# A block forward pass on one core: weight sums issued in whole groups on GpSimd, sums of a quad formed one step earlier on VectorE and ScalarE, and the spare split buffer moved by one block

## The chip, the cores and the metric

The kernel runs on one core of one Trainium2 chip. The metric is device microseconds of one execution: 1268.21 us, median of 3 runs (1267.97 to 1269.29). The profiled execution is the one of 1267.97 us; its trace spans 1266.2 us.

## The reference

One input of 512 tokens by 1024 features passes two blocks in float32. Cut to what matters:

```python
def first_block(x, ...):
    h = rms_norm(x, g_pre_mix)
    x = x + rms_norm(chunk_relpos_attention(h, w_qkv, w_o, rel_bias), g_post_mix)
    h = rms_norm(x, g_pre_ffn)
    return x + rms_norm((silu(h @ w_gate) * (h @ w_up)) @ w_down, g_post_ffn)

def hybrid_layer(x, ...):
    proj = rms_norm_2(x, norm_g) @ w_in            # 13 slices of features and 4 x 1024 gates
    y = (spatial gating, latent attention with top-k keys, gated convolution, forgetting attention)
    merged = sum(sigmoid(gates[n]) * (y[n] @ w_branch[n]) for n in range(4))
    return x + merged @ w_out                      # then a final rms_norm_2
```

## The kernel before

Everything is a stream of weight blocks of 128 x 2048 numbers (1 MiB). Each block is loaded into a raw tile, rounded by ScalarE to `w_hi` (`split_parts` of ScalarE, L820), and VectorE writes what is left, `w_lo = w_raw - w_hi` (`split_parts` of VectorE, L1408). TensorE multiplies three times for every tile (hi by hi, hi by lo, lo by hi: `product`, L2237 to L2239). "Split" is this pair of steps. Two pairs of buffers take turns for the splits (`split_at`, RING = 2), and a third, spare pair is used by one block only.

Three parts of the kernel use a 7-product scheme in the place of 8 products (2 by 2 blocks):

- gate and up projection: five *quads*, q = 0 to 4 (`up_quad`). A quad has seven products, in order on x11, t1, x21, t2, t3, t4, x22. The t's are sums of quarters of x: VectorE makes one (`up_form`, L1654 and L1656), ScalarE rounds it (`round_up_form`, L1017), VectorE splits it (`split_up_form`, L1683), in quad 0 alone. Of the weight blocks, four are loaded and three are sums: sum 1 and sum 4 are made in SBUF by an adding DMA of GpSimd (`add_up_weights`, L760) and sum 2 and the difference by VectorE (`sum_2` L1739, `sum_3` L1746). Sum 4 of a quad belongs to its seventh product. Products 1, 4, 5 and 6 share one pair of PSUM banks; product 6 starts when `up_add` (L1724) has read the bank.
- the down projection: three groups (`down0` to `down2`) of seven products, `split_left` (L1701) and `make_left` (L1717) make its left operands.
- the gates of two branches (`quad0`, `quad1`).

For the last two the summed weight blocks are made in DRAM (`sum_dram`) by GpSimd: five *groups*, numbered 0 to 4 as just listed, each with eight DMAs of 1 MiB (`sums_of_weights`). `begin` copies (L715), `add` adds to what is there (L718). Six of the eight are a chain, each needing the one before; two, for the "pair" sum, are a chain of their own.

All engines run lists in an order fixed by the program. An instruction waits for counters (semaphores) and everything behind it on that engine waits too. This is so on GpSimd too, where a DMA that must wait holds all that follows. Helpers that are written as generators (`split_parts`, `weight_sums`) are stepped from several places of the list, `step(g, n)`.

## Time and profile before

| what | value |
|---|---|
| median of 3 runs | 1268.21 us |
| the profiled execution | 1267.97 us, of which the trace spans 1266.2 us |
| TensorE busy | 1251.6 us (99%) |
| VectorE / ScalarE / GpSimd busy | 829.2 / 624.9 / 62.3 us |
| DMA queue of GpSimd | 52.43 MB, 17.9% of the 16 engines |

Busy time of TensorE is counted with matmuls that overlap: the starts of two in a row, not their lengths, tell its pace. Where TensorE waits, its row in a timeline carries the idle time and what ended it. A timeline row is: start in us, duration in us, engine, line, operation, output<-input, shapes, count of merged instructions, and idle time before it with its releaser.

### The profile page before, as it was taken

How to read it: one execution, taken by the hardware profiler on the slowest of the kernel's cores; microseconds unless marked ns; L12 is line 12 of the kernel's file. 1: busy time of each engine (PE TensorE's matmuls, PEld its weight loads, DVE VectorE, ACT ScalarE, POOL GpSimd, SP SyncE). 2: the span in 40 equal slices, each digit the busy share in tenths (PEclk: the TensorE clock that was granted, in tenths of full speed). 3: DMA queues.
4: the chain of work that ended last, by engine and by line, in shares of the span. 5: the costliest groups of instructions: out<-in, count | busy, mean ns of one | idle time of the engine just before them, and what ended most of it. 6: DMA issues, size and time to landing. Idle time of an engine off the chain costs nothing.

```text
span 1266.2 us, 18385 instructions
## 1 busy us (share of the span) xinstructions
PE 1251.6 (99%) x7031; PEld 1077.7 (85%) x7031; DVE 829.2 (65%) x1479; ACT 624.9 (49%) x1169; POOL 62.3 (5%) x103
## 2 busy tenths in 40 slices
PE   9999999999999999999999999999999999999998
PEld 7888777899999998887888888888878788999986
DVE  5377775788676588788565677764545534975664
ACT  5466665544445455655643333653344633453633
POOL 1000000100000000000200000000000000000000
PEclk9999999999999999999999999999999999999999
DMA  7268988258567855564525887023211122353531
GB/s 250 100 178 247 254 217 230 71 196 253 146 194 223 217 161 197 185 223 171 188 74 153 254 251 223 34 88 111 101 67 67 59 77 98 135 215 113 187 133 67
DMA packets 35223, 202.86 MB, mean 160 GB/s; under 512 B 4536, under 2 KB 5820, under 8 KB 13376
## 3 DMA queue, kind: packets, MB, share of 16 engines
q1 hardware_dynamic: 24792, 144.34, 31.9%
q0 software_dynamic: 7200, 52.43, 17.9%
q10 hardware_dynamic: 3144, 4.92, 1.2%
q8 instruction: 56, 0.92, 0.3%
q14 instruction: 31, 0.25, 0.1%
HBM read 193.28 MB, written 46.15 MB: 189 GB/s over the span
## 4 chain that ended last, share of the span: by engine, by line
PE 92%; DVE 4%; issue 2%; ACT 1%; DMA 0%; POOL 0%; ACTq 0%; SPq 0%; POOLq 0%; DVEq 0%
PE bank L2237 23%; PE bank L2239 23%; PE bank L2238 23%; PE sc L2414 3%; PE sc L2237 3%; PE sc L2239 3%; PE sc L2238 3%; PE tp L2423 2%; PE ob L2480 1%; PE ob L2438 1%; DVE w_lo L1408 1%; PE bank L2345 1%; PE bank L2355 1%; PE bank L2364 1%; DMA w_raw<-in_weights 0%
## 5 line engine op out<-in xcount | busy, mean ns | idle before, releaser
L1408 DVE TENSOR_TENSOR w_lo<-w_raw,w_hi 128x512 fp32r<-128x512 f32 (+1 forms) x389 | 283.7, 774 | 159.0 <-ACT w_hi L820 158.1
L2237 PE MATMUL bank<-xT_hi,w_hi 128*128 128x512 f32 (+1 forms) x960 | 350.6, 365 | 2.7 <-issue 2.5
L2239 PE MATMUL bank<-xT_hi,w_lo 128*128 128x512 f32 (+1 forms) x960 | 339.1, 353 | 0.0
L2238 PE MATMUL bank<-xT_lo,w_hi 128*128 128x512 f32 (+1 forms) x960 | 338.6, 353 | 0.0
L820 ACT ACTIVATE w_hi<-w_raw 128x512 fp32r<-128x512 f32 (+1 forms) x389 | 247.8, 693 | 137.0 <-PE bank L2239 103.9
L2237 PEld LDWEIGHTS bank<-xT_hi,w_hi 128*128 128x128 f32 x960 | 181.8, 189 | 29.9 <-issue 7.5
L2239 PEld LDWEIGHTS bank<-xT_hi,w_lo 128*128 128x128 f32 x960 | 181.6, 189 | 25.7
L2238 PEld LDWEIGHTS bank<-xT_lo,w_hi 128*128 128x128 f32 x960 | 182.0, 190 | 22.4 <-issue 1.2
L2237 PE MATMUL bank<-act_hi,w_hi 128*128 128x256 f32 (+1 forms) x288 | 95.4, 331 | 0.1
L2239 PE MATMUL bank<-act_hi,w_lo 128*128 128x256 f32 (+1 forms) x288 | 95.1, 330 | 0.0
L2238 PE MATMUL bank<-act_lo,w_hi 128*128 128x256 f32 (+1 forms) x288 | 95.1, 330 | 0.0
L829 ACT ACTIVATE arena<-bank 128x512 f32<-128x512 f32 x52 | 30.6, 597 | 107.2 <-PE bank L2239 102.2
L2237 PE MATMUL bank<-w_hi,act_hi 128*128 128x512 f32 (+1 forms) x196 | 76.3, 389 | 0.3 <-DVE act_f L1804 0.2
L2238 PE MATMUL bank<-w_lo,act_hi 128*128 128x512 f32 (+1 forms) x196 | 74.7, 381 | 0.0
L2239 PE MATMUL bank<-w_hi,act_lo 128*128 128x512 f32 (+1 forms) x196 | 74.7, 381 | 0.0
L2237 PE MATMUL bank<-w_hi,xT_hi 128*128 128x512 f32 (+1 forms) x168 | 62.0, 369 | 0.8 <-DVE w_lo L1408 0.7
L2239 PE MATMUL bank<-w_hi,xT_lo 128*128 128x512 f32 (+1 forms) x168 | 61.7, 367 | 0.0
L2238 PE MATMUL bank<-w_lo,xT_hi 128*128 128x512 f32 (+1 forms) x168 | 61.7, 367 | 0.0
L2237 PEld LDWEIGHTS bank<-act_hi,w_hi 128*128 128x128 f32 x288 | 54.7, 190 | 5.3 <-DVE w_lo L1408 0.3
L2239 PEld LDWEIGHTS bank<-act_hi,w_lo 128*128 128x128 f32 x288 | 54.7, 190 | 5.0
L2238 PEld LDWEIGHTS bank<-act_lo,w_hi 128*128 128x128 f32 x288 | 54.7, 190 | 4.9
L893 ACT ACTIVATE arena<-arena,negmax 128x128 f32<-128x128 f32 (+1 forms) x96 | 53.4, 557 | 10.8 <-DVE negmax L1537 4.6
(313 smaller groups left out, 2144.8 us busy)
## 6 DMA issues: line engine op xcount, KB each, us to landing
w_raw<-in_weights SPq DMA_DIRECT2D x89, 1024.0 KB, 5.0
sum_dram<-in_weights POOLq DMA_DIRECT2D x30, 1024.0 KB, 9.0
w_raw<-sum_dram SPq DMA_DIRECT2D x20, 1024.0 KB, 4.8
sum_dram<-sum_dram POOLq DMA_DIRECT2D x10, 1024.0 KB, 7.7
arena<-in_weights SPq DMA_DIRECT2D x7, 1024.0 KB, 9.9
act_f<-in_weights POOLq DMA_DIRECT2D x6, 1024.0 KB, 10.2
arena<-in_weights POOLq DMA_DIRECT2D x4, 1024.0 KB, 11.2
act_lo<-act_lo SPq DMA_DIRECT2D x24, 128.0 KB, 4.4
```

The costliest lines, as they stand in the source:

```text
L820: nc.scalar.activation(w_hi[SPLIT_AT[b]][:, cols], w_raw[SLOT[b]][:, cols], ACT.Copy)\
L829: nc.scalar.activation(dst, bank[e % 4][:, :], func).then_inc(bank_free[e % 4], 1)
L893: nc.scalar.activation(s_ring[:, u % 4, 0:nk], s_ring[:, u % 4, 0:nk], ACT.Exp, bias=negmax[:, u % 4:u % 4 + 1], scale=-1.0 if u < U_FOX e ...
L1408: nc.vector.tensor_tensor(w_lo[SPLIT_AT[b]][:, cols], w_raw[SLOT[b]][:, cols], w_hi[SPLIT_AT[b]][:, cols].bitcast(F32), ALU.subtract).then ...
L2237: nc.tensor.matmul(ps, hi_l, hi_r, start=first, stop=False, skip_group_check=onto)
L2238: nc.tensor.matmul(ps, hi_l, lo_r, start=False, stop=False, skip_group_check=onto)
L2239: return nc.tensor.matmul(ps, lo_l, hi_r, start=False, stop=last, skip_group_check=onto)
L2345: nc.tensor.matmul(bank[t][:, :], xT_hi[:, KW * i + k, tok], w_hi[i][:, part_columns(k)], start=t not in begun, stop=False)
L2355: nc.tensor.matmul(bank[t][:, :], xT_lo[:, KW * i + k, tok], w_hi[i][:, part_columns(k)], start=False, stop=False)
L2364: last = nc.tensor.matmul(bank[t][:, :], xT_hi[:, KW * i + k, tok], w_lo[i][:, part_columns(k)], start=False, stop=i == 1 and k == KW - 1)
L2414: last = nc.tensor.matmul(sc[i % 2][:, 0:P * (t + 1)], q, k, start=n == 0, stop=n == len(score_parts) - 1)
L2423: last = nc.tensor.transpose(tp[:, P * j:P * j + P], s_ring[:, u % 4, P * j:P * j + P], ident[:, :])
```

## The change

Four edits:

1. `split_at`: the spare pair of split buffers is used by the first block of `a_v` in the place of the last block of the down projection, and the blocks in turn behind it shift accordingly.
2. `sums_of_weights`: the first DMA of the pair is issued before the third one of the chain, the second before the fifth. Six steps in the place of eight. Groups 0 and 1 are stepped through where they were; group 2 is issued whole in quad 0, groups 3 and 4 whole at the end of GpSimd's list. Before, each quad took two steps.
3. Quad 0 on VectorE and ScalarE: t3 is made before the split of product 3's block, t4 before the split of product 5's block, and each is split one block later. In quad 4 `make_left("s2", 0)` goes ahead of the second `up_add`.
4. In the down projection the split of the last left operand goes ahead of `down_add(5, ...)`.

```diff
-        early = FIRST["a_v"] - 1
-        split_at[b] = RING if b == early else (b - (b > early)) % RING
+        split_at[b] = RING if b == FIRST["a_v"] else (b - (b > FIRST["a_v"])) % RING
...
                 if k:
                     pool.wait_ge(chain, 16 * 6 * k)
-                    pool.wait_ge(pair_, 16 * 2 * k)
                 begin(s1, a1, chain)
                 yield
                 pool.wait_ge(chain, 16 * (6 * k + 1))
                 add(s1, a2, chain)
                 yield
+                if k:
+                    pool.wait_ge(pair_, 16 * 2 * k)
+                begin(pair_sum, p1, pair_)
                 pool.wait_ge(chain, 16 * (6 * k + 2))
                 begin(s2, sum_dram[s1, :, :], chain)
                 yield
                 pool.wait_ge(chain, 16 * (6 * k + 3))
                 add(s2, a3, chain)
                 yield
-                pool.wait_ge(chain, 16 * (6 * k + 4))
-                begin(pair_sum, p1, pair_)
-                yield
                 pool.wait_ge(pair_, 16 * (2 * k + 1))
                 add(pair_sum, p2, pair_)
-                yield
-                pool.wait_ge(pair_, 16 * (2 * k + 2))
+                pool.wait_ge(chain, 16 * (6 * k + 4))
                 begin(s4, sum_dram[s2, :, :], chain)
...
-            weight_sums = sums_of_groups(range(len(GROUPS)))
+            def add_weights(groups):
+                step(sums_of_groups(groups), 6 * len(groups))
 
             pool.wait_ge(sc_ready, SUMS_FROM)
-            step(weight_sums, 8 * 2)
+            add_weights(range(2))
...
                 if q < UP_QUADS - 1:
                     first_sum(q + 1)
-                step(weight_sums, 2)
+                if q == 0:
+                    add_weights(range(2, N_DOWN))
...
-            step(weight_sums, 8 * len(GROUPS))
+            add_weights(range(N_DOWN, len(GROUPS)))
...
                 up_out(q, 0, kept(p1))
                 split(up + 2)
-                if q:
+                if q == 0:
+                    round_up_form("t3")
+                else:
                     act.wait_ge(hidden_done, 2 * q)
                 up_out(q, 1, kept(p5))
                 split(up + 3)
                 if q == 0:
-                    round_up_form("t3")
+                    round_up_form("t4")
...
                 split(up + 5)
-                if q == 0:
-                    round_up_form("t4")
...
                 sum_2(q)
+                if q == 0:
+                    up_form("t3")
                 split(up + 2)
                 sum_3(q)
+                if q == 0:
+                    split_up_form("t3")
                 split(up + 3)
                 if q == 0:
-                    up_form("t3")
-                    split_up_form("t3")
+                    up_form("t4")
                 if last:
                     split_left(0, 0)
                 split(up + 4)
+                up_add(q, 2, p1, 0, 0)
                 if q == 0:
-                    up_form("t4")
-                else:
-                    up_add(q, 2, p1, 0, 0)
+                    split_up_form("t4")
                 if last:
                     make_left("s1", 0)
                 split(up + 5)
-                if q == 0:
-                    split_up_form("t4")
-                    up_add(q, 2, p1, 0, 0)
                 if last:
                     split_left(0, 1)
+                    make_left("s2", 0)
                 up_add(q, 4, p5, 2, 2)
                 split(up + 6)
                 if last:
-                    make_left("s2", 0)
                     split_left(0, 2)
...
                 if n == 18:
                     down_add(5, p5, 2)
-                    split_left(6, 2)
...
-                if n < 17:
+                if j < PRODUCTS - 1:
                     split_left(j + 1, b)
```

ScalarE's list moves with VectorE's: `round_up_form("t3")` from behind the split of product 4's block to ahead of `up_out(q, 1, ...)`, `round_up_form("t4")` from behind the split of product 6's block to ahead of that of product 5's.

GpSimd's list in quads 0 and 1 before. `act_f<-in_weights` and `arena<-in_weights` are sums in SBUF (sum 4 of quad 0, sum 1 of quad 1, then sum 4 of quad 1, sum 1 of quad 2), `sum_dram` is group 2:

```order
L760 DMA act_f<-in_weights 128x2048 [waits w_split,up_summed]
L760 DMA arena<-in_weights 128x2048 [waits w_loaded4]
L715 DMA sum_dram<-in_weights 128x2048 [waits pair_summed,chain_summed]
L718 DMA sum_dram<-in_weights 128x2048 [waits chain_summed]
L760 DMA arena<-in_weights 128x2048 [waits w_split,up_summed]
L760 DMA act_f<-in_weights 128x2048 [waits w_loaded3]
L715 DMA sum_dram<-sum_dram 128x2048 [waits chain_summed]
L718 DMA sum_dram<-in_weights 128x2048 [waits chain_summed]
```

The same stretch after (the lines have numbers lower by one or two):

```order
L758 DMA act_f<-in_weights 128x2048 [waits w_split,up_summed]
L758 DMA arena<-in_weights 128x2048 [waits w_loaded4]
L714 DMA sum_dram<-in_weights 128x2048 [waits chain_summed]
L717 DMA sum_dram<-in_weights 128x2048 [waits chain_summed]
L714 DMA sum_dram<-in_weights 128x2048 [waits pair_summed]
L714 DMA sum_dram<-sum_dram 128x2048 [waits chain_summed]
L717 DMA sum_dram<-in_weights 128x2048 [waits chain_summed]
L717 DMA sum_dram<-in_weights 128x2048 [waits pair_summed]
L714 DMA sum_dram<-sum_dram 128x2048 [waits chain_summed]
L717 DMA sum_dram<-in_weights 128x2048 [waits chain_summed]
L758 DMA arena<-in_weights 128x2048 [waits w_split,up_summed]
L758 DMA act_f<-in_weights 128x2048 [waits w_loaded3]
```

Between the pair of `L760` rows of quad 0 and that of quad 1 there were two DMAs of group 2, and now there are all eight; the lists of quads 2 to 4 hold no `sum_dram` rows any more.

VectorE's list in quad 0 before, from sum 2 to the split of product 6's block (`w_lo<-` rows are splits of weight blocks, `arena<-xT_hi` begins t3, `SCALAR_TENSOR_TENSOR` begins t4, `act_lo<-arena` and `xT_lo<-arena` split them, `act_f<-act_f,bank` is `up_add`):

```order
L1739 TENSOR_TENSOR act_f<-act_f,w_raw 128x2048 [waits w_split]
L1408 TENSOR_TENSOR w_lo<-w_raw,w_hi 128x1024 [waits w_rounded] x2
L1746 TENSOR_TENSOR w_raw<-act_f,arena 128x2048 [waits w_loaded2,up_summed]
L1408 TENSOR_TENSOR w_lo<-act_f,w_hi 128x1024 [waits w_rounded] x2
L1656 TENSOR_TENSOR arena<-xT_hi 128x1024
L1656 TENSOR_TENSOR arena<-arena,xT_lo 128x1024 [waits up_step] x2
L1683 TENSOR_TENSOR act_lo<-arena,act_hi 128x1024 [waits up_rounded,up_made]
L1408 TENSOR_TENSOR w_lo<-w_raw,w_hi 128x1024 [waits w_rounded] x2
L1654 SCALAR_TENSOR_TENSOR arena<-arena,xT_hi 128x1024
```

And after:

```order
L1738 TENSOR_TENSOR act_f<-act_f,w_raw 128x2048 [waits w_split]
L1655 TENSOR_TENSOR arena<-xT_hi 128x1024
L1655 TENSOR_TENSOR arena<-arena,xT_lo 128x1024 [waits up_step] x2
L1407 TENSOR_TENSOR w_lo<-w_raw,w_hi 128x1024 [waits w_rounded,up_made]
L1407 TENSOR_TENSOR w_lo<-w_raw,w_hi 128x1024 [waits w_rounded]
L1745 TENSOR_TENSOR w_raw<-act_f,arena 128x2048 [waits w_loaded2,up_summed]
L1682 TENSOR_TENSOR act_lo<-arena,act_hi 128x1024 [waits up_rounded]
L1407 TENSOR_TENSOR w_lo<-act_f,w_hi 128x1024 [waits w_rounded] x2
L1653 SCALAR_TENSOR_TENSOR arena<-arena,xT_hi 128x1024
L1655 TENSOR_TENSOR arena<-arena,xT_lo 128x1024 [waits up_step]
L1407 TENSOR_TENSOR w_lo<-w_raw,w_hi 128x1024 [waits w_rounded,up_made]
```

The three instructions of t3 moved past two block splits (products 3 and 4) and the difference, and t4's two instructions past the split of product 5's block.

## Rows read from the trace of the kernel before

**Rows 1.** The page: busy time by engine, and the chain's share by engine.

```profile
PE 1251.6 (99%) x7031; PEld 1077.7 (85%) x7031; DVE 829.2 (65%) x1479; ACT 624.9 (49%) x1169; POOL 62.3 (5%) x103
...
PE 92%; DVE 4%; issue 2%; ACT 1%; DMA 0%; POOL 0%; ACTq 0%; SPq 0%; POOLq 0%; DVEq 0%
```

**Rows 2.** Windows: stretch, length, busy per engine, granted clock, DMA share, GB/s.

```profile
80.00:226.00 146.00, 146.00 (x792) 114.71 (x791) 101.89 (x307) 97.96 (x254) 11.52 (x16) 1.00 0.82 226
...
280.00:310.00 30.00, 27.37 (x226) 26.94 (x225) 26.91 (x24) 14.79 (x18) 2.73 (x4) 1.00 0.73 213
340.00:480.00 140.00, 139.88 (x1162) 139.49 (x1161) 96.38 (x93) 70.06 (x83) 9.37 (x12) 1.00 0.72 198
```

**Rows 3.** TensorE's timeline: products 3 and 6 of quad 0, product 7 of quad 1.

```profile
285.18 0.28 PE L2237 MATMUL bank<-xT_hi,w_hi 128*128 128x256 f32 x1
...
305.60 0.36 PE L2237 MATMUL bank<-xT_hi,w_hi 128*128 128x256 f32 x1 [2.53 <-issue]
...
351.74 0.28 PE L2237 MATMUL sc<-xT_hi,w_hi 128*128 128x256 f32 x1
```

**Rows 4.** VectorE's timeline in quad 0.

```profile
280.19 2.28 DVE L1739 TENSOR_TENSOR act_f<-act_f,w_raw 128x2048 f32<-128x2048 f32 x1
282.39 2.35 DVE L1408 TENSOR_TENSOR w_lo<-w_raw,w_hi 128x1024 fp32r<-128x1024 f32 x2
...
287.02 2.36 DVE L1408 TENSOR_TENSOR w_lo<-act_f,w_hi 128x1024 fp32r<-128x1024 f32 x2
289.30 1.22 DVE L1656 TENSOR_TENSOR arena<-xT_hi 128x1024 f32<-128x1024 f32 x1
290.55 2.48 DVE L1656 TENSOR_TENSOR arena<-arena,xT_lo 128x1024 f32<-128x1024 f32 x2
```

**Rows 5.** GpSimd's timeline in quads 0, 1 and 4.

```profile
289.93 0.86 POOL L760 DMA_DIRECT2D act_f<-in_weights  x1 [33.44 <-DVE w_lo L1408]
...
309.57 0.84 POOL L718 DMA_DIRECT2D sum_dram<-in_weights  x1 [17.34 <-DMA sum_dram<-in_weights]
333.46 0.89 POOL L760 DMA_DIRECT2D arena<-in_weights  x1 [23.05 <-DVE w_lo L1408]
...
454.42 0.87 POOL L760 DMA_DIRECT2D act_f<-in_weights  x1 [18.28 <-DVE w_lo L1408]
...
468.42 0.84 POOL L718 DMA_DIRECT2D sum_dram<-in_weights  x1 [12.57 <-DMA sum_dram<-in_weights]
```

**Rows 6.** ScalarE's timeline: the rounding of product 7's block in quad 1.

```profile
346.26 2.01 ACT L820 ACTIVATE w_hi<-arena 128x1024 fp32r<-128x1024 f32 x2 [3.35 <-PE bank L2239]
```

**Rows 7.** Lines L715 (copies), then L718 (additions): from issue to landing.

```profile
DMA to landing us min/median/max: 5.0/7.5/20.3
...
DMA to landing us min/median/max: 8.5/9.1/10.9
```

**Rows 8.** TensorE's timeline: the last block of the down projection.

```profile
581.19 0.62 PE L2237 MATMUL bank<-act_hi 128*128 128x512 f32 x1 [1.94 <-DVE arena_r L1408]
```

**Rows 9.** Window just behind it (columns as in rows 2).

```profile
582.00:583.00 1.00, 1.00 (x4) 0.77 (x3) 0.56 (x1) 1.00 (x3) 0.34 (x1) 0.50 0.90 123
```

**Rows 10.** GpSimd and SyncE: last groups' DMAs go on; first load of their sums.

```profile
679.47 0.59 POOL L715 DMA_DIRECT2D sum_dram<-sum_dram  x1
...
1076.27 0.33 SPq L580 DMA_DIRECT2D w_raw<-sum_dram  x1
```

**Rows 11.** VectorE's and TensorE's timelines: product 6 of quad 4.

```profile
466.44 1.45 DVE L1724 TENSOR_TENSOR act_f<-act_f,bank 128x512 f32<-128x512 f32 x2
...
467.22 0.36 PE L2237 MATMUL bank<-xT_hi,w_hi 128*128 128x256 f32 x1
```

**Rows 12.** VectorE's timeline: the addition ahead of the last down product.

```profile
569.06 1.32 DVE L1804 TENSOR_TENSOR act_f<-act_f,bank 128x512 f32<-128x512 f32 x2
```

**Rows 13.** ScalarE's and TensorE's timelines: the block behind `a_v`.

```profile
611.74 2.20 ACT L820 ACTIVATE w_hi<-w_raw 128x512 fp32r<-128x512 f32 x4 [1.12 <-PE bank L2304]
...
615.05 0.33 PE L2237 MATMUL bank<-w_hi,xT_hi 128*128 128x200 f32 x1 [0.69 <-DVE w_lo L1408]
```

## The prediction

> **What bounds the kernel now.** I read the page first: TensorE is busy 1251.6 of 1266.2 us and is 92% of the chain that ended last [rows 1]. So the time is TensorE's instruction list plus the places where it stands still, and every edit here is priced by what it does to those places. The windows by stage come next: from 340 to 480 us TensorE idles 0.12 us in all, while 280 to 310 loses 2.63 us [rows 2]. A stop anywhere in the gate/up stage therefore reaches the end undiminished; nothing behind it has slack to take it back. Then the timelines of the engines at each place that the diff touches, and last GpSimd's, which is busy 5% but whose idle time is waiting inside its own list.
>
> I call the seven products of a quad 1 to 7. One takes (351.74 - 305.60)/8 = 5.77 us [rows 3], 48 matmuls 0.12 us apart. In quad 0 product 3 starts at 285.18, product 6 at 305.60 after 2.53 us idle, and product 7 of quad 1 at 351.74.
>
> **Part 1: VectorE's order in quad 0.** The sum t3 (three instructions, 1.25 us apart by 289.30 to 290.55 [rows 4]) moves ahead of the split of product 3's block. After a sum of 2.2 us (280.19 to 282.39) that split now starts at 282.39 + 3.75 = 286.14. Halves take 1.22 and 1.14 us, so the first is ready at 287.36 and TensorE, ready at 285.18, starts at 287.44: 2.26 us of new standstill, and 0.42 more for the second half (the first carries 0.72 us of matmuls). Product 3 ends at 293.6. VectorE goes on: difference 2.2, t3's rest 1.15, product 4's split 2.3 (done 294.1, instead of 287.02 + 2.36 = 289.4 now), t4's two instructions to 296.5, ScalarE rounds t4 (1.05) and only then product 5's block, VectorE splits that by 300.0 and 301.2. Product 5 was ready at 299.4, so it loses 1.1 and ends at 306.3. The addition that frees product 6's bank now has its own slot behind t4's split and product 6's split: first bank at 306.4. Product 6 starts at 306.5 instead of 305.60: **+0.9**. The wait of 2.5 us that the edit aims at does vanish, but its length comes back in front of products 3 and 5. Cover gone, the bound on the bad side is the 2.68 that it adds at product 3 alone with nothing returned; on the good side the 2.53 us idle are saved and nothing is lost. I take +0.9, between them, as each step of it has its own row.
>
> **Part 2: where the weight sums stand on GpSimd.** This is the large term. Now each quad takes two steps of group 2. A triple of DMAs goes out (block sum of this quad, first sum of the next, one step), and only the last step waits: 17.34 us behind the triple [rows 5]. In the changed list all eight DMAs of group 2 stand between quad 0's and quad 1's block sums, five of them a chain, and GpSimd waits at each link before it can reach quad 1's block sum. What needs that block is product 7 of quad 1: ScalarE rounds it at 346.26, after a wait for TensorE and not for the DMA [rows 6]. From its issue at 333.46 that is 12.8 us, little more than one landing.
>
> The chain, from rows. Quad 0's block sum is issued when product 4's split is done, 294.1 + 0.55 = 294.7 (now 289.93). The triple ahead of the first addition takes 309.57 - 289.93 = 19.6 [rows 5]. An addition lands after 8.5 to 10.9, median 9.1, a copy after 5.0 at best, median 7.5 [rows 7]. Two in the queue, an addition and a copy, take 468.42 - 454.42 = 14.0 [rows 5]; the third costs 5.6 more by the triple. Link by link: (a) triple, 19.6; (b) addition, pair copy behind it, then the second copy, which queues behind the pair copy: 18.5 (17 to 20); (c) addition, pair addition, copy: 19 (17 to 22); (d) last addition, then quad 1's block sum behind it: 14 (13 to 16). Landing L = 294.7 + 71.1 = 365.8. Bounds from both sides: with every step at its shortest and nothing queued behind another, 19.6 + 2 x (8.5 + 5.0) + 9.1 = 55.7 gives 350.4; all at the longest (22, 20, 22, 16) gives 374.7.
>
> From landing to product 7: half a rounding and half a split, 1.17 + 1.22 + 0.16 (handing over) = 2.55, and 0.42 for the second half. Product 7 would start at 351.74 + 0.9 = 352.6 undisturbed. Standstill = 365.8 + 2.97 - 352.6 = **+16.2** (0.8 to 25). Below nothing it can't go: the only thing it could return is a shorter queue in quads 2 to 4, where TensorE does not wait at all [rows 2]. After such an idle the clock falls: after 1.94 us idle at the end of the down projection [rows 8] TensorE worked at 0.50 of its clock [rows 9], so 1.2 and not 2.4 GHz, with 512-column matmuls about 0.43 instead of 0.23 us apart for eight of them: **+1.6**. Between 0 and 3, since 2.53 us of idle in quad 0 [rows 3] brought no fall.
>
> The other groups are covered. Groups 0 and 1 get one more DMA in flight beside attention, where TensorE is busy 146.00 of 146 us [rows 2] although 226 GB/s move. Groups 3 and 4 start afresh behind the last mask, at 679.47: 16 DMAs of at most 10.9 end by 854, and the first load that reads a sum of theirs is issued at 1076.27 [rows 10]. 0 each.
>
> The Trainium skill, "DMA: Bandwidth & Descriptors", section "Anatomy of one DMA - SWDGE (gpsimd) path", fits 2.0 us plus the bytes by 436 GB/s, by which a 1 MiB step is an estimated 4.4 us. The trace does not agree: 9.1 for an addition [rows 7]. By the page's figure the five links end about 22 us after 294.7 and the block sum lands near 326, well ahead of 346; it is the third rival.
>
> **Part 3: quad 4.** A sum of 1.14 us (the pitch of such an instruction) moves ahead of the addition that frees product 6's bank. VectorE comes to that addition at 466.44 and TensorE starts at 467.22 right behind it, so it is on the path [rows 11]: **+1.1**. It would be 0 if VectorE had been idle before it, and 1.2 is the whole instruction.
>
> **Part 4: the end of the down projection.** The split of the last left operand moves ahead of the addition at 569.06 [rows 12], which the last product's bank waits for: 0.87 later there. But at 581.19 TensorE waits 1.94 us [rows 8] for a split whose chain through VectorE and ScalarE keeps its length, so this is absorbed: 0, with -1.6 possible if the shorter idle keeps the clock up. The spare buffer now goes to the first block of a_v. The block behind a_v's two, cwf, then takes the place of a down block and no longer waits until a_v's first block is used up: ScalarE's 1.12 us wait for TensorE at 611.74 goes, and with it the gap at 615.05 (TensorE 0.84 late, 0.69 of it idle) [rows 13]. The split would be ready at 614.0, needed at 614.2: **-0.8** (-0.8 to 0).
>
> **The sum.** 0.9 + 16.2 + 1.6 + 1.1 - 0.8 = +19.0. It goes on the profiled execution's own 1267.97 (the median is 1268.21): **1287**.
>
> **Rivals.** (1) *The queue is worse than two and three at a time*: five additions of 9.1 and three copies of 7.5 served strictly one by one behind the triple. Then L is 294.7 + 19.6 + 68 = 382, standstill 33, total 1304. For it: the contention with the loads; against it: an addition and a copy took 14.0 together, not 16.6. 9%.
> (2) *Faster*: product 6's wait in quad 0 goes and nothing comes back. One place, one price: -2.5, with -0.8 from part 4, 1264.7. It decides if product 3's split is still ready by 285.18, so if t3's three instructions fit before it; VectorE has no gap there [rows 4], and part 2 would have to cost nothing. 3%.
> (3) *The chain is short enough*: DMA steps of half their measured length, block sum landed by 346. Total 1267.97 + 0.9 + 1.1 - 0.8 = 1269.2. Against it: the least sum of rows gives 350, though with a standstill of under 1 us. 5%.
> (4) *The change does not move the sums as it reads*, since a wait is already met and GpSimd passes: for a chain, each link waits for the DMA before, so no. 1%, about 1269.
>
> **How the numbers follow.** Forecast 82%, its own range 1277 to 1295. Faster by over 0.2% (2.5 us, about what a measurement of this kernel can tell): 3%; within: 6%; slower 91%. The range, 1277 to 1297, holds nearly all of the forecast's case and stops short of the rivals on either side (1304, and 1269 and below), which hold 18%; it is drawn 2 us towards the first of them.
>
> **What would show it.** GpSimd's timeline: eight issues between quad 0's and quad 1's block sum, the latter near 351 to 356. TensorE: one idle of 14 to 18 us near 352 before product 7 of quad 1, at granted clock 0.5 behind it; 2.3 us of idle near 285. No gap at 615. It is wrong in size if the sum's landing is not 358 to 374, and in kind if product 7 of quad 1 starts without waiting.

## The result: 1287.7 us, 1.6% slower, and the profile after

The changed kernel took 1287.7 us (median of 4 runs, 1285.9 to 1293.2) beside 1268.75 for the kernel before on the same chip (4 runs, 1267.97 to 1269.89). The ratio is 1.0155, with a 95% interval of 1.0125 to 1.0187: about 20 us more, between 16 and 24. The forecast was 1287. The mechanism that was to carry it, GpSimd's list held by the chain of group 2, is there. Under the total, though, one step was wrong and one term was too small, by 2.3 us each; that the total fits all the same is partly luck.

The profiled execution took 1291.09 us, 3.4 above the median, and spans 1289.3. Its terms are therefore measured against its own sum, 1289.3 - 1266.2 = 23.1. I aligned the matmuls of the two traces in order. The *shift* of a matmul is its start after minus its start before; a place that costs time is a place where the shift grows. (The changed kernel's line numbers are one to three lower: products L2234 to L2236, VectorE's split L1407, copies L714, additions L717, sums in SBUF L758.)

| where | shift before it, behind it | grows by | forecast |
|---|---|---|---|
| first 20 us | 0, +0.3 | +0.3 | - |
| attention, 115 to 206 us | +0.3, +2.6 | **+2.3** | 0 |
| quad 0, products 3 to 6 | +2.6, +3.4 | +0.8 | +0.9 |
| quad 1, product 7: standstill | +3.4, +21.9 | **+18.5** | +16.2 |
| the clock behind it | +21.9, +23.7 | +1.8 | +1.6 |
| quad 4, product 6 | +23.7, +24.9 | +1.1 | +1.1 |
| end of the down projection | +24.9, +24.0 | -0.8 | 0 |
| the block behind `a_v`'s | +24.0, +23.2 | -0.8 | -0.8 |
| the rest | | -0.1 | - |

TensorE's timeline of the changed kernel shows the new standstills (start, duration, engine, line, operation, output<-input, shapes, count, and in brackets the idle time ahead with what ended it). Three of its pieces are copied, 123 to 179, 290 to 303 and 373 to 493 us:

```profile
123.19 0.33 PE L2411 MATMUL sc<-act_lo,act_hi 128*128 128x128 f32 x1 [1.40 <-DMA act_hi<-act_hi]
...
178.66 0.33 PE L2411 MATMUL sc<-act_lo,act_hi 128*128 128x128 f32 x1 [0.32 <-DMA act_hi<-act_hi]
...
290.19 0.36 PE L2234 MATMUL bank<-xT_hi,w_hi 128*128 128x256 f32 x1 [2.26 <-DVE w_lo L1407]
...
302.75 0.35 PE L2234 MATMUL bank<-act_hi,w_hi 128*128 128x256 f32 x1 [0.47 <-ACT act_f L1043]
...
373.64 0.55 PE L2234 MATMUL sc<-xT_hi,w_hi 128*128 128x256 f32 x1 [18.32 <-ACT arena L1043]
...
492.08 0.36 PE L2234 MATMUL bank<-xT_hi,w_hi 128*128 128x256 f32 x1 [1.26 <-issue]
```

The first two rows are of attention, where the kernel before had no idle at all [rows 2]. 290.19 answers to product 3 of [rows 3], 373.64 to its product 7, 492.08 to product 6 of [rows 11]. The 18.32 us carry the label "ACT arena", which is a read-out and not the cause. ScalarE's timeline says which wait ended last: the rounding of that block (in the kernel before a wait for TensorE, [rows 6]) now waits for the DMA that adds the block sum.

```profile
371.11 2.00 ACT L819 ACTIVATE w_hi<-arena 128x1024 fp32r<-128x1024 f32 x2 [24.77 <-DMA arena<-in_weights]
```

And GpSimd's timeline shows why this DMA is late. Beside [rows 5]:

```profile
297.34 0.86 POOL L758 DMA_DIRECT2D act_f<-in_weights  x1 [38.27 <-DVE w_lo L1407]
297.89 1.19 POOL L758 DMA_DIRECT2D arena<-in_weights  x1
298.44 1.20 POOL L714 DMA_DIRECT2D sum_dram<-in_weights  x1
317.66 0.84 POOL L717 DMA_DIRECT2D sum_dram<-in_weights  x1 [18.02 <-DMA sum_dram<-in_weights]
318.19 0.83 POOL L714 DMA_DIRECT2D sum_dram<-in_weights  x1
327.76 0.54 POOL L714 DMA_DIRECT2D sum_dram<-sum_dram  x1 [8.73 <-DMA sum_dram<-in_weights]
336.20 1.67 POOL L717 DMA_DIRECT2D sum_dram<-in_weights  x2 [7.90 <-DMA sum_dram<-sum_dram]
344.85 0.54 POOL L714 DMA_DIRECT2D sum_dram<-sum_dram  x1 [6.98 <-DMA sum_dram<-in_weights]
357.45 0.80 POOL L717 DMA_DIRECT2D sum_dram<-in_weights  x1 [12.05 <-DMA sum_dram<-sum_dram]
357.98 1.17 POOL L758 DMA_DIRECT2D arena<-in_weights  x1
```

The last row is quad 1's block sum. Its operand was ready near 337 (333.46 in [rows 5], plus the shift of 3.4); GpSimd reached it at 357.98, behind eight DMAs of group 2 and five waits of 7 to 18 us.

Two windows (columns as in [rows 2]) complete this: TensorE's granted clock behind the standstill, and behind the shorter idle at the end of the down projection.

```profile
373.60:378.20 4.60, 4.56 (x23) 4.59 (x24) 4.35 (x5) 3.32 (x4) 0.00 (x0) 0.56 0.86 242
606.00:611.00 5.00, 5.00 (x23) 4.12 (x24) 4.27 (x10) 2.10 (x5) 0.55 (x1) 1.00 0.62 213
```

The first is almost wholly at 1.2 GHz (0.5), the second wholly at 2.4, where the kernel before had 0.50 [rows 9].

### The profile page after: what moved, and what is told of

It is laid out like the page before. It is cut to its first block, busy times and chain, and to the rows that moved or that the text cites. A ratio compares the mean times of both kernels' runs of the same rounds, so it can differ in the third digit from the quotient of the medians.

```text
span 1289.3 us, 18379 instructions
## 1 busy us (share of the span) xinstructions
PE 1252.8 (97%) x7031; PEld 1078.9 (84%) x7031; DVE 830.4 (64%) x1479; ACT 624.8 (48%) x1169; POOL 62.0 (5%) x103
## 4 chain that ended last, share of the span: by engine, by line
PE 82%; DMA 6%; DVE 5%; issue 3%; ACT 2%; POOL 1%; ACTq 0%; SPq 0%; DVEq 0%; POOLq 0%
PE bank L2234 21%; PE bank L2236 20%; PE bank L2235 20%; DMA sum_dram<-in_weights 3%; PE sc L2411 3%; PE sc L2234 3%; PE sc L2235 2%; PE sc L2236 2%; PE tp L2420 2%; DMA act_hi<-act_hi 2%; PE ob L2435 1%; DVE w_lo L1407 1%; PE ob L2477 1%; DMA arena<-in_weights 1%; ACT w_hi L819 1%
## 5 line engine op out<-in xcount | busy, mean ns | idle before, releaser
L1407 DVE TENSOR_TENSOR w_lo<-w_raw,w_hi 128x512 fp32r<-128x512 f32 (+1 forms) x387 | 284.0, 779 | 162.8 <-ACT w_hi L819 161.9
L2234 PE MATMUL bank<-xT_hi,w_hi 128*128 128x512 f32 (+1 forms) x960 | 350.8, 365 | 3.7 <-DVE w_lo L1407 2.3
L2236 PE MATMUL bank<-xT_hi,w_lo 128*128 128x512 f32 (+1 forms) x960 | 339.0, 353 | 0.0
L2234 PEld LDWEIGHTS bank<-xT_hi,w_hi 128*128 128x128 f32 x960 | 181.8, 189 | 31.2 <-issue 8.4
L2236 PEld LDWEIGHTS bank<-xT_hi,w_lo 128*128 128x128 f32 x960 | 181.6, 189 | 25.6
L2234 PE MATMUL bank<-act_hi,w_hi 128*128 128x256 f32 (+1 forms) x288 | 95.4, 331 | 0.5 <-ACT act_f L1043 0.5
L2236 PE MATMUL bank<-act_hi,w_lo 128*128 128x256 f32 (+1 forms) x288 | 95.1, 330 | 0.0
L2234 PE MATMUL bank<-w_hi,act_hi 128*128 128x512 f32 (+1 forms) x202 | 78.9, 390 | 2.3 <-DVE w_lo L1407 1.1
L2236 PE MATMUL bank<-w_hi,act_lo 128*128 128x512 f32 (+1 forms) x202 | 77.1, 382 | 0.0
L2234 PEld LDWEIGHTS bank<-act_hi,w_hi 128*128 128x128 f32 x288 | 54.7, 190 | 5.8 <-issue 0.6
L2234 PE MATMUL sc<-xT_hi,w_hi 128*128 128x256 f32 x144 | 41.7, 289 | 18.3 <-ACT arena L1043 18.3
L2236 PEld LDWEIGHTS bank<-act_hi,w_lo 128*128 128x128 f32 x288 | 54.7, 190 | 5.0
L2234 PE MATMUL bank<-w_hi,xT_hi 128*128 128x512 f32 (+1 forms) x156 | 57.2, 367 | 0.1
L2236 PE MATMUL bank<-w_hi,xT_lo 128*128 128x512 f32 (+1 forms) x156 | 57.1, 366 | 0.0
```

The costliest lines, as they stand in the source:

```text
L1407: nc.vector.tensor_tensor(w_lo[SPLIT_AT[b]][:, cols], w_raw[SLOT[b]][:, cols], w_hi[SPLIT_AT[b]][:, cols].bitcast(F32), ALU.subtract).then ...
L2234: nc.tensor.matmul(ps, hi_l, hi_r, start=first, stop=False, skip_group_check=onto)
L2236: return nc.tensor.matmul(ps, lo_l, hi_r, start=False, stop=last, skip_group_check=onto)
```

## The experiments

Ratios are to the kernel before on the same chip, with 95% intervals; 0.001 is 1.3 us. Where a term is smaller than an interval, the verdict comes from the aligned trace.

| kernel | median us | before | ratio (interval) |
|---|---|---|---|
| changed, group 2 two steps per quad | 1271.11 | 1269.53 | 1.0015 (1.0005 to 1.0025) |
| changed, group 2 four steps, then two | 1270.17 | 1269.53 | 1.0009 (0.9999 to 1.0019) |
| changed, weight sums wholly as before | 1269.39 | 1269.53 | 0.9998 (0.9988 to 1.0007) |
| before, group 2 in old order whole in quad 0 | 1292.01 | 1269.53 | 1.0177 (1.0155 to 1.0199) |
| before, pair overlapped in groups 0 and 1 | 1271.02 | 1269.66 | 1.0006 (0.9997 to 1.0014) |
| before, changed order in quad 0 | 1269.46 | 1269.24 | 1.0004 (0.9995 to 1.0014) |
| before, last split earlier | 1270.32 | 1269.24 | 1.0007 (0.9997 to 1.0018) |
| before, spare pair moved | 1268.87 | 1269.24 | 0.9997 (0.9987 to 1.0008) |
| before, t3's sum early | 1267.33 | 1269.24 | 0.9987 (0.9978 to 0.9997) |
| before, quad 0 rearranged another way | 1265.25 | 1269.66 | 0.9964 (0.9951 to 0.9978) |
| the same with the spare pair moved | 1264.58 | 1269.66 | 0.9960 (0.9947 to 0.9972) |

The last experiment is the kernel before once more, for its profile.

### Is it the place of group 2? (undo that alone)

```diff
-                if q == 0:
-                    add_weights(range(2, N_DOWN))
+                if q < 3:
+                    step(group_2, 2)
```

> The changed kernel with one thing undone: group 2's six steps are issued two per quad (quads 0 to 2), each behind that quad's block sum, in the place of all six in quad 0; the overlapped pair stays. Theory (the chain of group 2 ahead of quad 1's block sum made the standstill of 18.3 us, and the slow clock of 1.8 us behind it came from that standstill): both go, TensorE does not wait before product 7 of quad 1, 1287.7 - 18.5 - 1.8 = about 1267.5 by the medians (1271 by the profiled execution, which was 3 us above the median). Rival (the changed sums cost by their volume or by the overlap, wherever they stand): the time stays above 1275. Rival (the slow clock stretch has another origin, the order of VectorE in quad 0): 1.8 us stay behind, 1269.5, with a granted clock near 0.5 in quad 1.

Measured: the standstill and the slow clock are gone. TensorE's timeline has product 7 of quad 1 at 355.82, 4.1 us later than before, which is the shift it already carried (start of the kernel 1.4, attention 1.8, quad 0 0.8):

```profile
355.82 0.28 PE L2235 MATMUL sc<-xT_hi,w_hi 128*128 128x256 f32 x1
```

The time is 1.0015 of before, not 1.0155, so this one placement is worth 18 us by the ratios (20.3 by the two terms in the profile). Both rivals fall: the time is well below 1275, and there is no slow stretch in quad 1 without the standstill. My 1267.5 was 3.6 too low: I had taken the 20.3 of a profiled execution that lay 3.4 above the median off the median. The kernel before, too, was 0.8 slower here (1269.53) than beside the changed kernel (1268.75).

### Does the price go by the number of links?

First the burst without the rest of the change, and in the old order of steps, where the pair's two DMAs are links of the same list, seven waits in the place of five:

```diff
-                step(weight_sums, 2)
+                if q == 0:
+                    step(weight_sums, 8)
```

> The kernel before with one thing done: group 2's eight steps, in their old order with every DMA of the pair waited for in the chain, all in quad 0. Theory (GpSimd's list is held link by link): there are seven waits in the place of five, so quad 1's block sum is issued later than in the changed kernel. Links behind the first three DMAs (19.6 us): addition 9.1, copy 7.5, addition 9.1, pair copy 7.5, pair addition 9.1, copy 7.5, then addition and block sum together 14.0: landing at 289.9 + 0.5 + 83.4 = 374, standstill of product 7 of quad 1 = 374 + 3.0 - 351.7 = 25 us, total 1268 + 25 + 1.8 = 1295. Rival (the cost is the traffic of two DMAs side by side, which the old order lacks): standstill under 10 us, total below 1280. Rival (the changed kernel's time comes from its other edits): 1268.

Measured: 22.5 us slower by the ratio. In GpSimd's timeline the block sum goes out 68.8 us behind quad 0's (60.6 in the changed kernel), and product 7 starts at 375.93, 21.2 us later than its shift before it (2.9) would put it:

```profile
291.35 0.87 POOL L760 DMA_DIRECT2D act_f<-in_weights  x1 [33.44 <-DVE w_lo L1409]
...
354.43 0.54 POOL L715 DMA_DIRECT2D sum_dram<-sum_dram  x1 [10.05 <-DMA sum_dram<-in_weights]
359.58 0.82 POOL L718 DMA_DIRECT2D sum_dram<-in_weights  x1 [4.60 <-DMA sum_dram<-sum_dram]
360.12 1.19 POOL L760 DMA_DIRECT2D arena<-in_weights  x1
```

The slow clock behind it added 2.8. Against my 25 us of standstill this is 3.8 less: 1.9 because issue to landing took 82.0 us in all where I had 83.9, 1.5 because TensorE lost as much to a slow clock in quad 0, behind the point where the chain begins, and 0.4 for a half split that I had added. Both rivals fall. The copy from `sum_dram` to `sum_dram`, alone in the queue, takes 5.2 us here (354.43 to 359.58); in the changed kernel the same copy, queued beside the pair's addition, took 12.6 (344.85 to 357.45). Overlapping the pair saves 8 us of GpSimd's list, not the two whole links that it removes.

Then fewer links, in the changed kernel:

```diff
-                if q == 0:
-                    add_weights(range(2, N_DOWN))
+                if q < 2:
+                    step(group_2, (4, 2)[q])
```

> The changed kernel with group 2's first four steps in quad 0 and the last two in quad 1. Theory (standstill = landing of the block sum + 3.0 - 352.6 shifted): GpSimd is through with four steps right behind the issue of the second addition, near 336, reaches quad 1's block sum when its operand is ready (337), and this lands about 14 us later, 351; harmless would be 349.7. So a standstill of about 1 us (0 to 5) in the place of 18.3, no slow clock: total about 1288 - 20 + 1 = 1269 by the medians. Rival (what holds TensorE is not the number of links but any additional DMA in flight ahead of the block sum): standstill of 8 us or more, total above 1276.

Measured: no standstill. GpSimd reaches the block sum at 338.47, directly behind the second addition, and ScalarE starts to round at 354.39, so the sum took 15.9 us. TensorE's product 7 follows at 356.92 without idle, 0.2 later than its shift of 5.0 alone would put it, and its second half loses 0.4 more: the landing is only just in time, at a price of 0.6 us. ScalarE's wait shows how near it was:

```profile
354.39 2.01 ACT L820 ACTIVATE w_hi<-arena 128x1024 fp32r<-128x1024 f32 x2 [6.47 <-DMA arena<-in_weights]
```

1.0009, and the 8 us of the rival are excluded. Two of the five waits moved behind the block sum take away all but 0.6 of the 18.5 us.

### What does the overlap cost in attention?

The changed kernel with the weight sums wholly as before (old order inside a group, two steps per quad):

> The changed kernel with the whole edit of the weight sums undone (old order inside a group, two steps per quad, groups 3 and 4 as before); the edits of VectorE, ScalarE and of the spare buffer stay. Theory: against e1 this takes away only the overlap of pair and chain in groups 0 to 2; the 2.2 us that TensorE lost in attention (waits for the doubled key copies) go: about 2 us below e1, 1265.5 to 1268, and no idle of TensorE at 123 and 178 us. Left of the change are +0.8 in quad 0, +1.1 in quad 4, -0.8 behind the down projection and -1 to -2 in the clock at its end: within 1 us of the kernel before. Rival (attention's waits come from chance between executions): same as e1 within 0.5 us.

Measured: 0.9998, so 1.7 of a thousandth (2.2 us) below the first experiment, which differs from it in the overlap alone. In its trace the shift does not grow in attention, and TensorE has no wait for a key copy. The total of 1269.39 is above the 1265.5 to 1268 that I had expected: that sum counted the clock at the end of the down projection as a gain of 1 to 2, which it is not (below). Then the converse, the overlap alone, put into the kernel before (the changed order of steps where `g < 2`, the old one for the rest):

```diff
+                if g < 2:
+                    ... (the six steps of the changed kernel)
+                    return
...
-            step(weight_sums, 8 * 2)
+            step(weight_sums, 6 * 2)
```

> The kernel before with only this: in groups 0 and 1, which run beside attention, the pair's two DMAs are issued beside the chain's (six steps), groups 2 to 4 stay as they were. Theory (two 1 MiB DMAs side by side on GpSimd's queue make the small copies of the keys land late): TensorE waits for a key copy near 122 us and falls behind by 1 to 2.3 us there, and by nothing elsewhere: total +1.5, about 1270.5 beside 1269. Rival (chance between executions): no wait for a key copy, no change in attention, 1269.

Measured by the trace: the shift grows by 2.5 us between 110 and 180 us, half near 122 and half near 177, and TensorE waits at the same two matmuls as in the changed kernel. By the ratio the kernel is 0.8 us slower (-0.4 to +1.8), which alone would not show it and is less than this one trace says. The four profiles with the overlap lose 1.0, 1.8, 2.3 and 2.5 us in attention: the cause is shown, its size differs between executions. GpSimd's and TensorE's timelines of this kernel:

```profile
109.23 1.70 POOL L718 DMA_DIRECT2D sum_dram<-in_weights  x2 [9.44 <-DMA sum_dram<-sum_dram]
...
123.19 0.33 PE L2441 MATMUL sc<-act_lo,act_hi 128*128 128x128 f32 x1 [0.97 <-DMA act_hi<-act_hi]
```

Two additions go out together at 109.23; SyncE issues the small copies of the keys (`act_lo<-act_lo`, `act_hi<-act_hi`, 128 KB each, line L622) right behind, from 110.96 on. How long these 32 copies take from issue to landing, first in the kernel before, then in this one:

```profile
DMA to landing us min/median/max: 2.3/4.7/9.1
```

```profile
DMA to landing us min/median/max: 2.3/8.9/14.6
```

So a second 1 MiB DMA in flight on GpSimd's queue doubles the median of the small copies on another queue, and the longest one grows by 5.5 us; the copy at 111 is the one that TensorE needs at 122. The Trainium skill, "DMA: Bandwidth & Descriptors", section "SWDGE vs HWDGE vs iDMA", says that the two kinds of queue feed different internal queues of each DMA engine, which serves them in turn. By that rule more work in one makes the other's transfers later, and the two rows agree.

### Quad 0, quad 4 and the end of the down projection, each alone

Quad 0's new order in the kernel before:

```diff
                 sum_2(q)
+                if q == 0:
+                    up_form("t3")
                 split(up + 2)
                 sum_3(q)
+                if q == 0:
+                    split_up_form("t3")
                 split(up + 3)
                 if q == 0:
-                    up_form("t3")
-                    split_up_form("t3")
+                    up_form("t4")
...
```

> The kernel before with only quad 0's order changed on VectorE and ScalarE (t3's sum ahead of the split of product 3, t4's ahead of the split of product 5, the addition that frees product 6's bank ahead of t4's split). Theory (VectorE has no time to spare in quad 0, so the wait only moves): the idle of 2.53 us before product 6 goes, 2.3 us of idle stand before product 3 and about 0.5 to 1.1 before product 5, product 6 starts 0.9 us later than in the kernel before: total +0.9, about 1269. A slow clock behind the idle of product 3 would add up to 0.5 more by itself. Rival (the old wait goes and nothing returns): product 6 2.5 us earlier, 1265.7.

Measured: the shift goes from -0.2 to +2.2 before product 3, to +3.2 in product 5, and is +0.6 at product 6: +0.8 in all. The time is 1.0004. TensorE's timeline:

```profile
287.42 0.36 PE L2236 MATMUL bank<-xT_hi,w_hi 128*128 128x256 f32 x1 [2.26 <-DVE w_lo L1408]
```

The last split earlier:

```diff
                     down_add(5, p5, 2)
-                    split_left(6, 2)
...
-                if n < 17:
+                if j < PRODUCTS - 1:
                     split_left(j + 1, b)
```

> The kernel before with only the split of the down projection's last left operand moved ahead of the last addition. In the changed kernel the last product but one starts 0.86 us later and the last one 1.2 to 2.4 us earlier, with its clock not fallen. Theory (the split that comes 0.87 later at the addition makes the wait of 1.94 us at the last product shorter by as much, about 1.1, and with so short an idle the clock stays up): this edit alone shows both, +0.87 near 569.8, and behind 582 -1.2 to -1.6 with a granted clock above 0.9: total -1 to -1.5, about 1267. Rival (the gain comes from the spare buffer's other place, since the blocks behind it change their buffers): here only the +0.87, absorbed, clock 0.5 near 582 as before, total 1268.

Measured, in TensorE's timeline: the new wait at the last product's bank, and the old one shorter by as much.

```profile
574.48 0.50 PE L2236 MATMUL bank<-w_hi,act_hi 128*128 128x512 f32 x1 [1.08 <-DVE act_f L1804]
...
584.97 0.47 PE L2236 MATMUL bank<-act_hi 128*128 128x512 f32 x1 [1.13 <-DVE arena_r L1408]
```

+0.87, then -0.91: absorbed, as forecast in the prediction. Behind it the clock stayed at 1.00, and the shift fell by 1.6 more, 0.8 of which came back at and near the transposes at 602. I had expected this as the gain of the shorter idle, and it is not (next section): the time is 1.0007 and not 0.999.

The spare pair alone:

```diff
-        early = FIRST["a_v"] - 1
-        split_at[b] = RING if b == early else (b - (b > early)) % RING
+        split_at[b] = RING if b == FIRST["a_v"] else (b - (b > FIRST["a_v"])) % RING
```

> The kernel before with only the spare pair of buffers given to the first block of a_v in the place of the down projection's last block. Theory: the wait of ScalarE near 611.7 for TensorE goes and with it the idle of 0.7 us at 615.05: -0.8; nothing else changes except that the last product of the down projection now shares its pair of buffers with a block before it. Total about 1267.4. Rival (it also takes away the wait at 581.6 and keeps the clock, -1.6 more): 1265.8, and the last product starts without 1.94 us of idle. Rival (a new wait at 599 to 601 of 0.6 to 0.8 us, seen in the changed kernel before the transposes, belongs to this edit): 1268.

Measured: the matmul of [rows 13] starts at 613.11 without idle, and the shift falls there from -1.1 to -1.9: -0.8, and it reaches the end of the kernel. The median, 0.4 us lower (-1.6 to +1.0 by the ratio), can't tell. Its idle of 1.94 near 581 is unchanged, so the first rival falls. The second does too: the shift grows by 0.8 near the transposes at 599, but as much in kernels that hold no such edit.

Quad 4 was not run alone. In the changed kernel and its three variants above its product 6 comes 1.1 us later, and in no variant of the kernel before.

### Is the clock the kernel's or the execution's?

> The kernel before, unchanged, profiled once more. In its first profile the clock stayed up behind the 2.53 us idle in quad 0 and fell to 0.5 behind the 1.94 us idle near 581; kernels with the same two idles showed the opposite (fall behind the first, 1.1 us; none behind the second). Theory (whether the clock falls behind an idle of 2 to 2.5 us differs between executions of one kernel, so the 1.2 us that the changed kernel seemed to gain near 606 is not the change's): this profile differs from the first in at least one of the two places. Rival (it is fixed by the kernel): both as in the first profile. Total about 1269 either way.

Measured (1269.38 us): both places differ. The windows of this execution, first in product 6 of quad 0 (behind 2.54 us of idle), then in the last product of the down projection (behind 1.94):

```profile
307.00:309.00 2.00, 2.00 (x11) 2.00 (x11) 2.00 (x2) 0.00 (x0) 0.00 (x0) 0.50 1.03 434
...
584.00:585.00 1.00, 1.00 (x6) 0.82 (x5) 0.33 (x1) 1.00 (x3) 0.55 (x1) 1.00 0.45 74
```

and the first of the two places in the first profile, where the second had the 0.50 [rows 9]:

```profile
306.10:308.10 2.00, 2.00 (x19) 2.00 (x19) 2.00 (x2) 0.00 (x0) 0.00 (x0) 1.00 1.00 422
```

One kernel, the same two idles, opposite clocks. By the aligned traces the slow stretch in quad 0 costs 1.5 us and not the 1.1 of my expectation; the one at 581 costs 1.6, of which 0.8 is taken back near the transposes behind it. So the -0.8 at the end of the down projection in the comparison above is a property of the profile that I started from, not of the change: aligned with this second profile of the kernel before, the changed kernel and the one with the last split earlier both come out of that place with the shift they had before it, to 0.1 us. The Trainium skill, "TensorE: Matmul & The Clock Gate", section "What's actually happening", says that the number of slow matmuls varies between runs of one kernel. Its case is the start of a kernel; these two profiles agree, and show it behind an idle in the middle.

Over all profiles the granted clock fell to 0.5 behind the 2.53 us before product 6 in four of six, behind the 2.26 us before product 3 in two of five, behind the 1.94 us near 581 in two of nine, and behind the 1.1 us that the earlier last split leaves there in none of five. Whether the shorter idle makes a fall rarer, these counts are too small to say.

### A version that beats both

t3's sum needs only x, and VectorE has idle time ahead of quad 0:

```diff
             up_form("t1")
+            up_form("t3")
             split_up_form("t1")
...
                 if q == 0:
-                    up_form("t3")
                     split_up_form("t3")
```

> The kernel before with t3's three-instruction sum moved to where VectorE waits, right behind t1's sum and ahead of t1's split (near 265), in the place of quad 0. VectorE idles 1.20, 0.66, 0.51, 1.67 and 0.30 us between 265 and 277, 4.3 in all, and TensorE is busy with the plain blocks there. Theory (what holds product 6 in quad 0 is VectorE's amount of work between 280 and 306, not its order): 3.7 us leave that stretch, the idle of 2.53 us before product 6 goes, and nothing comes back at 275.8 (t1 and its block are split 4 us ahead of their use): total -2.5, about 1265.7. Rival (the sums' place delays the split of product 1 or 2): idle of 1 us or more near 276 or 280, total 1267 or above. Rival (product 6 waits for something else, its own block's split at 306.0): total unchanged.

Measured: product 2 loses 0.6, and product 6 comes 1.0 us earlier in all, where 2.5 were expected; the ratio is 0.9987. The last rival falls. The first holds to 0.6 of its 1 us, and 1267.33 lies where it put the time (1267 or above). VectorE's timeline shows waits for ScalarE, whose order I had left alone:

```profile
278.38 0.69 DVE L1690 TENSOR_TENSOR arena<-act_f,bank 128x512 f32<-128x512 f32 x1 [1.67 <-ACT act_f L829]
...
294.12 2.36 DVE L1408 TENSOR_TENSOR w_lo<-w_raw,w_hi 128x1024 fp32r<-128x1024 f32 x2 [1.17 <-ACT w_hi L820]
...
300.31 2.36 DVE L1408 TENSOR_TENSOR w_lo<-arena,w_hi 128x1024 fp32r<-128x1024 f32 x2 [1.44 <-ACT w_hi L820]
```

The first of these idles, 1.67 us, is in the kernel before too (at 275.79); the last, 1.44, is new. So ScalarE's roundings of t2 and t4 were moved as well, and the addition put where VectorE idled at 299:

```diff
-            round_up_form("t2")
             read_out(silu_plain[:, 1, :], USE["gu"] + 2, ACT.Silu)
             split(up + 1)
+            round_up_form("t2")
...
                 up_out(q, 3, kept(u2))
+                if q == 0:
+                    round_up_form("t4")
                 split(up + 5)
-                if q == 0:
-                    round_up_form("t4")
...
                 if q == 0:
                     up_form("t4")
-                else:
-                    up_add(q, 2, p1, 0, 0)
+                up_add(q, 2, p1, 0, 0)
+                if q == 0:
+                    split_up_form("t4")
```

> The kernel before with quad 0 rearranged another way: t3's sum right behind t1's (near 265, as in the run before), ScalarE rounds t2 only behind its read-out and rounding of the second plain block, and behind t4's sum come at once the first addition and the split of t4, and only then the split of product 6's block. In the run with t3 early alone, VectorE still idled 1.67 us near 277, 1.17 near 293 and 1.44 near 299, product 2 lost 0.37 and product 6 kept 1.3 us of its idle. Theory (VectorE's work in front of product 6 has to fill those idles too): the second half of the 2.5 us goes, product 6 starts without idle: total -2.5, about 1266.5 beside 1269. Rival (product 6 needs the read-out of product 5's bank, which no order makes earlier): 1.3 us of idle stay, total -1.2. Rival (the addition so early waits for the bank of product 4 and holds the splits): product 5 or 6 later than with t3 early alone, total above -1.

Measured: product 2 loses nothing, product 6's idle of 2.53 us is gone, and product 5 no longer loses 0.45 us ahead of its second half: product 6 comes 2.9 us earlier in all. 0.9964 (0.9951 to 0.9978). Both rivals fall. VectorE still idles 1.86 us for ScalarE ahead of product 5's split, so not every idle had to be filled; which of the moves (t2's rounding, t4's, the addition) gave how much was not tried. With the spare pair:

> The same rearrangement of quad 0, and the spare pair of buffers at the first block of a_v as in the changed kernel, which alone took away the 0.8 us at 615. Theory (the two lie at places with nothing between them that could take either back): -2.5 - 0.8 = -3.3, about 1265.7 beside 1269, an interval wholly below 1. Rival (the gain at 615 is taken back by the waits behind it): same as the rearrangement alone.

Measured: -2.9 in quad 0, -0.8 at 615; 1264.58 us, 0.9960 (0.9947 to 0.9972), faster than both kernels. The window from 275 to 310 us holds no idle to speak of, beside 2.63 us in [rows 2]:

```profile
275.00:310.00 35.00, 34.95 (x291) 34.77 (x291) 29.33 (x26) 18.63 (x23) 2.30 (x3) 1.00 0.59 169
```

The median gain is 5.1 us (3.6 to 6.7), and the two terms give 3.7, near the lower end. The slow clock that followed the 2.53 us idle in four of six profiles, at 1.5 us, can no longer occur there, by which an estimated 1.0 more is gained on average. That is argued from few profiles and not shown.

## Why the prediction came out right in its total and not in each step

- **The place and the kind of the loss: right.** Eight issues between the two block sums, one long idle before product 7 of quad 1, a clock of 0.5 behind it, 2.3 us near 290, none at 615 (shifted places). Undoing the placement alone gives the time back.
- **The size of the standstill: 16.2 forecast, 18.5 measured.** By links, issue to issue:

| link | forecast | measured |
|---|---|---|
| (a) triple to first addition | 19.6 | 20.3 |
| (b) to the second addition | 18.5 | 18.5 |
| (c) to the last addition | 19 | 21.3 |
| (d) to the landing of the block sum | 14 | 13.7 |

  The sum is 2.7 over the forecast, nearly all in (c): the last copy queued behind the pair's addition for 12.6 us. The landing was at 371.1 and not 365.8, still inside the 358 to 374; 2.6 of that difference is the shift that TensorE had too and so costs nothing, 2.7 is real, and the 0.42 that I had added for the second half of the split did not arise at the slow clock. 16.2 + 2.7 - 0.4 = 18.5. Two of the signs were missed with it: the block sum was issued at 357.98 and not at 351 to 356, and the idle was 18.3 and not 14 to 18.
- **"The other groups are covered... 0 each": wrong for groups 0 and 1, 2.3 us in this profile.** The step looked at TensorE's busy share and at the total traffic in attention, 226 GB/s, which indeed hardly changed (227). What it should have looked at is the latency of the small key copies between `act` tiles: one is issued at 111 us and needed near 121.5, and their medians from issue to landing went from 4.4 and 4.9 us (`act_lo`, `act_hi`) to 7.4 and 8.6. The step had no price because I read "TensorE never waits here" as a margin, when it only says that the margin isn't negative. For groups 3 and 4 the 0 held.
- **Quad 0: +0.9 forecast, +0.8 in the changed kernel and alone. Quad 4: +1.1, +1.1. The block behind `a_v`'s: -0.8, -0.8.** Each was a chain of rows in one place, and the totals hold to a tenth. Inside quad 0 two errors cancel: product 5 lost 0.6 and not 1.1, and product 6 got 2.6 back and not 2.9.
- **The clock behind the standstill: +1.6 forecast, +1.8 measured** (and 2.8 behind the longer one of the second experiment).
- **The end of the down projection: 0 forecast, with -1.6 possible; -0.8 against the first profile, 0.0 against the second.** The exchange of waits (+0.87 and the idle from 1.94 to 1.14) is as foreseen. The rest is the clock of one execution.
- **The rivals.** The queue served strictly one by one (1304) fell: three in the queue took 20.3 and two 13.7. The short chain (1269) fell: the block sum landed at 371.1, not by 346. That the sums don't move (1269) fell with the eight issues. Faster (1264.7) fell by quad 0's own order: the wait did come back. The two faster versions get there another way, by taking t3's sum out of the stretch in which VectorE has no idle time to spare.

The missed 2.3 and the undersized 2.3 are set off by the 0.8 and by the profiled execution lying 3.4 us above the median. An answer within 1 us is therefore partly luck; the terms above support it to some 4 us.

## What to carry to other kernels

A wait inside a list costs not what it protects but what stands behind it: before moving a chain of dependent DMAs, look for the next urgent issue on the same engine, and count links times landing time up to it. Here five links of 8 to 20 us stood ahead of a DMA whose result was used 12.8 us after its issue, little more than one landing, and moving two of the waits behind it was enough. A region where TensorE never waits says nothing of how near it is to waiting: read the landing times of the small transfers on its path before adding traffic beside them. And to fill an engine's idle time, follow its releaser: moving VectorE's sum alone gave 1.0 us, moving ScalarE's roundings and the addition with it gave 2.9.

## What the runs showed of the hardware that I had not expected

- Behind an idle of 1.9 to 2.5 us the granted clock falls to 0.50 in some executions of one kernel and stays at 1.00 in others, 1.5 to 1.6 us apart. A single profile can't be used to price such a term.
- The first 20 us of the kernel differ by 0 to 3.3 us between executions of programs that are the same there. The three profiles that lose most (2.3 to 2.9 us against the first) each show a granted clock of 0.50 between 12.4 and 14.8 us, and no other does; here is the window of the one with the last split earlier. Together with the falls behind the later idles this is scatter that medians of a few runs carry and that an aligned trace can tell from the edit.

```profile
12.00:14.00 2.00, 2.00 (x6) 1.60 (x5) 2.00 (x6) 1.76 (x5) 0.00 (x0) 0.50 1.01 412
```

- A copy of 1 MiB inside DRAM took 5.2 us alone and 12.6 behind one addition; two DMAs side by side took 13.7 and 14.0, three 20.3. Overlap on this queue shortened the chain by 8 us, less than the two links that it hid.
